# Retention half of the output projection in pieces among the attention units

### What is the reference?

```python
D_MODEL, SEQ, RET_HEADS, NSA_HEADS = 1024, 512, 4, 8

def hybrid_layer(x, ...):
    h = x @ w_in
    o_ret = jax.nn.silu(rg) * retention(rq, rk, rv, positions)               # (1, 512, 512)
    o_nsa = native_sparse_attention(nq, nkc, nvc, nks, nvs, nkw, nvw, ...)   # (1, 512, 512)
    mix = jnp.concatenate([o_ret, o_nsa], axis=-1) @ w_out                   # 1024 x 1024
    x = layer_norm(DN_ALPHA * x + mix, ln1_g, ln1_b)
    x = layer_norm(DN_ALPHA * x + memory_cross_attention(x, mem, w_xq, w_xkv, w_xo), ln2_g, ln2_b)
    y = moe(x, w_router, ...)
    return layer_norm(DN_ALPHA * x + y, ln3_g, ln3_b)

# in native_sparse_attention, for each block of 128 queries:
#   o = g0 * o_compressed + g1 * softmax(selected scores) @ v_sel + g2 * softmax(window scores) @ v_win
```

### What does the change do?

The half of the output projection that takes the retention rows (`k` = 0 to 3) is taken out of `mixed_out` and runs in 16 pieces `out_part(u)`, one behind the scores of every second attention unit. A piece is two matmuls of the program, 128x512, and two pieces make one group in `op[1]`. VectorE adds a finished group to `alpha * x` with `add_part`, and the next group waits for that. The value products of all pairs go to `op[0]`, so a pair's first value product waits for the copy of the pair before, and ScalarE makes that copy as soon as the pair is done. `mixed_out` keeps the rows `k` = 4 to 7, and its result is added with the factor 1.

```diff
--- before.py
+++ after.py
@@ -458,6 +458,7 @@
     att_scored, x_scored = sem("att_scored"), sem("x_scored")
     max_ready, exp_ready, prob_ready = sem("max_ready"), sem("exp_ready"), sem("prob_ready")
     pt_done, pt_copied = sem("pt_done"), sem("pt_copied")
+    part_done, part_added = sem("part_done"), sem("part_added")
     var_ready, std_ready = sem("var_ready"), sem("std_ready")
     ln_ready = sem("ln_ready")
     xmax_ready, xexp_ready, xprob_ready = sem("xmax_ready"), sem("xexp_ready"), sem("xprob_ready")
@@ -993,8 +994,10 @@
             pr, q, br = ATT[n]
             if n % (2 * TT) == 0:
                 take("o", OUTP, outp_free, ("nsa", pr))
+                if pr >= 1:
+                    copied(OUTP, outp_free, "nsa", pr - 1)
             pe.wait_ge(pt_copied, n + 1)
-            o = op[OUTP.no("nsa", pr) % 2]
+            o = op[0]
             g, cols = 2 * pr // HPG, slice(q * P, (q + 1) * P)
             heads = [(2 * pr + i, o[ND * i:ND * i + ND, cols]) for i in range(2)]
             if br == 0:
@@ -1006,6 +1009,23 @@
                               start=False, stop=(br == 1 and k == q))
             last.then_inc(pv_done_at(n)[0], 1)
 
+        w_out = [chunk_parts(("out", n))[0] for n in range(2)]
+
+        def out_part(u):
+
+            t, half, k0 = u // 4, u // 2 % 2, 2 * (u % 2)
+            if u == 0:
+                copied(OUTP, outp_free, "ret", RH - 1)
+                copied(TRAN, tran_free, "oret", TT - 1)
+                copied(TRAN, tran_free, "oret", TT - 2)
+            if u % 2 == 0:
+                pe.wait_ge(*chunk_loaded(("out", half)))
+                pe.wait_ge(part_added, u // 2)
+            for k in (k0, k0 + 1):
+                last = mm(op[1][:, :], mixT[:, k, t * P:(t + 1) * P], w_out[half][:, k, :], start=(k == 0), stop=(k == RH - 1))
+            if u % 2 == 1:
+                last.then_inc(part_done, 1)
+
         LAG = 2
         pe.wait_ge(mask_made, 2)
         for t in range(2):
@@ -1015,6 +1035,8 @@
         for n in range(len(ATT) + LAG + 1):
             if n < len(ATT):
                 att_scores(n)
+                if n % 2 == 1:
+                    out_part(n // 2)
             if LAG <= n < len(ATT) + LAG:
                 att_T(n - LAG)
             if n >= LAG + 1:
@@ -1033,16 +1055,13 @@
                 pe.wait_ge(tran_free[m % 2], m // 2 + 1)
 
 
-        w = [chunk_parts(("out", n))[0] for n in range(2)]
-        for n in range(2):
-            pe.wait_ge(*chunk_loaded(("out", n)))
         for b in range(2):
             pe.wait_ge(outp_free[b], (RH + NH // 2) // 2)
         def mixed_out(t):
             for n in range(2):
                 b = take("p", PROJ, proj_free, ("out", t, n))
-                for k in range(KD):
-                    last = mm(pp[b][:, :], mixT[:, k, t * P:(t + 1) * P], w[n][:, k, :], start=(k == 0), stop=(k == KD - 1))
+                for k in range(RH, KD):
+                    last = mm(pp[b][:, :], mixT[:, k, t * P:(t + 1) * P], w_out[n][:, k, :], start=(k == RH), stop=(k == KD - 1))
                 last.then_inc(proj_done, 1)
 
 
@@ -1544,7 +1563,7 @@
 
         def copy_pair(pr):
             b = take(OUTP, outp_done, outp_free, "nsa", pr)
-            nc.scalar.activation(mixT[:, 4 + pr, :], op[b][:, :], ACT.Copy).then_inc(outp_free[b], 1)
+            nc.scalar.activation(mixT[:, 4 + pr, :], op[0][:, :], ACT.Copy).then_inc(outp_free[b], 1)
 
         LAG = 2
         for n in range(len(ATT) + LAG):
@@ -1565,7 +1584,7 @@
                 if m >= 4:
                     act.wait_ge(*pv_done_at(m - 4))
                 nc.scalar.activation(PT[m % 4][:, :, cols], tp2[:, :, cols], ACT.Copy).then_inc(pt_copied, 1)
-                if m % (2 * TT) == 3 and m > 4:
+                if m % (2 * TT) == 0 and m >= 2 * TT:
                     copy_pair(m // (2 * TT) - 1)
         copy_pair(NH // 2 - 1)
 
@@ -1943,6 +1962,13 @@
                 V.tensor_scalar(v, v, rinv[:, 0, 2 * n % 8 + i:2 * n % 8 + i + 1], gate[:, q, c:c + 1], ALU.mult, ALU.mult)\
                     .then_inc(prob_ready, 1)
 
+        def add_part(o):
+
+            t, half = divmod(o, 2)
+            x = xres[:, t, half * 512:(half + 1) * 512]
+            dve.wait_ge(part_done, o + 1)
+            V.scalar_tensor_tensor(out=x, in0=x, scalar=ALPHA, in1=op[1][:, :], op0=ALU.mult, op1=ALU.add).then_inc(part_added, 1)
+
         for n in range(len(ATT)):
             q = ATT[n][1]
             dve.wait_ge(att_scored, n + 1)
@@ -1950,7 +1976,11 @@
                 .then_inc(max_ready, 1)
             if n >= 1:
                 scale_prob(n - 1)
+            if n >= 4 and n % 4 == 0:
+                add_part(n // 4 - 1)
         scale_prob(len(ATT) - 1)
+        add_part(2 * TT - 1)
+        dve.wait_ge(part_added, 2 * TT)
 
         def add_norm(which, kind, t):
 
@@ -1958,7 +1988,8 @@
                 b = PROJ.no(kind, t, n) % 2
                 wait_done(dve, PROJ, proj_done, kind, t, n)
                 half = xres[:, t, n * 512:(n + 1) * 512]
-                link(V.scalar_tensor_tensor(out=half, in0=half, scalar=ALPHA, in1=pp[b][:, :], op0=ALU.mult, op1=ALU.add))
+                link(V.scalar_tensor_tensor(out=half, in0=half, scalar=1.0 if which == 0 else ALPHA, in1=pp[b][:, :],
+                                            op0=ALU.mult, op1=ALU.add))
                 dve.sem_inc(proj_free[b], 1)
                 mark(V.bn_stats(stat[:, n, :], half))
             link()
```

### What did one profiled run look like?

How to read it: one execution, slowest core, us unless ns; L and a number is a source line. 1 busy time by engine, 2 the same in 40 slices (tenths; PEclk the granted TensorE clock), 3 DMA queues, 4 the chain that set the end, 5 groups by cost and what they waited for, 6 DMA issues and landing times.

```text
span 1281.0 us, 14076 instructions
## 1 busy us (share of the span) xinstructions
PE 1218.7 (95%) x4816; PEld 613.9 (48%) x4816; DVE 430.6 (34%) x1379; ACT 271.1 (21%) x618; POOL 136.5 (11%) x121
## 2 busy tenths in 40 slices
PE   7999999999989999999998999999898999999986
PEld 3444555675654444645553444444343444444432
DVE  4210341245643300425752322323232333232326
ACT  2101123325640100412300111111111111111113
POOL 1000000000000000000011222212121212221210
PEclk9999999998999999999998999999998999999998
DMA  9211231630000434240469799999999999999985
GB/s 349 87 66 36 66 105 66 230 125 8 2 1 1 169 137 164 99 160 33 154 237 368 267 385 404 381 382 389 396 391 396 398 389 393 399 397 391 406 294 198
DMA packets 71646, 298.37 MB, mean 233 GB/s; under 512 B 10030, under 2 KB 17326, under 8 KB 46880
## 3 DMA queue, kind: packets, MB, share of 16 engines
q1 hardware_dynamic: 55664, 255.09, 49.8%
q0 software_dynamic: 15920, 42.49, 12.0%
HBM read 280.94 MB, written 31.98 MB: 244 GB/s over the span
## 4 chain that ended last, share of the span: by engine, by line
PE 86%; DVE 5%; DMA 3%; ACT 3%; issue 3%; SPq 0%; DVEq 0%; ACTq 0%
PE proj L1236 24%; PE proj L812 13%; PE outp L1244 12%; PE proj L1045 4%; PE proj L1068 4%; PE tran L1220 3%; PE proj L1112 3%; DMA wgu<-in_w_up 3%; PE proj L915 2%; PE proj L1134 2%; PE proj L925 2%; PE tran L782 2%; PE tran L988 1%; PE outp L1005 1%; PE outp L1083 1%
## 5 line engine op out<-in xcount | busy, mean ns | idle before, releaser
L1236 PE MATMUL proj<-wgu,xgT 128*128 128x512 f32 (+1 forms) x960 | 324.5, 610 | 15.5 <-issue 12.8
L1236 PEld LDWEIGHTS proj<-wgu,xgT 128*128 128x128 f32 (+1 forms) x960 | 126.0, 167 | 182.4 <-issue 180.2
L812 PE MATMUL proj<-ring,xT 128*128 128x512 f32 (+1 forms) x448 | 186.5, 572 | 3.2 <-DMA ring<-in_w_in 2.4
L1244 PE MATMUL outp<-wdown,eactT 128*128 128x512 f32 (+1 forms) x480 | 163.7, 599 | 1.9 <-ACT eactT L1677 1.9
L812 PEld LDWEIGHTS proj<-ring,xT 128*128 128x128 f32 x448 | 84.5, 193 | 91.2 <-issue 84.8
L2218 DVE TENSOR_TENSOR eact<-egate,proj 128x256 f32<-128x256 f32 x45 | 19.0, 421 | 229.9 <-ACT egate L1671 229.9
L1244 PEld LDWEIGHTS outp<-wdown,eactT 128*128 128x128 f32 (+1 forms) x480 | 59.7, 165 | 73.2 <-issue 70.6
L713 POOL DMA_INDIRECT sum_rows<-ysb,scur x45 | 71.5, 1589 | 143.6 <-DVE ysb L2206 77.6
L707 POOL DMA_INDIRECT xg<-x_rows,gidx x47 | 48.7, 1037 | 344.9 <-issue 137.5
L1671 ACT ACTIVATE egate<-proj 128x256 f32<-128x256 f32 x45 | 17.3, 384 | 303.6 <-PE proj L1236 303.6
L2206 DVE TENSOR_SCALAR ysb<-outp,wcur 128x512 f32<-128x512 f32 x45 | 33.8, 751 | 115.1 <-PE outp L1244 115.1
(11 more groups left out here) (338 smaller groups left out, 1271.2 us busy)
## 6 DMA issues: line engine op xcount, KB each, us to landing
wgu<-in_w_gate SPq DMA_DIRECT2D x64, 1024.0 KB, 26.8
wgu<-in_w_up SPq DMA_DIRECT2D x64, 1024.0 KB, 32.3
wdown<-in_w_down SPq DMA_DIRECT2D x64, 1024.0 KB, 31.5
ring<-in_w_in SPq DMA_DIRECT2D x5, 2048.0 KB, 16.0
ring<-in_w_xkv SPq DMA_DIRECT2D x4, 2048.0 KB, 8.0
ring<-in_w_out SPq DMA_DIRECT2D x2, 2048.0 KB, 13.8
ring<-in_w_xq SPq DMA_DIRECT2D x2, 2048.0 KB, 12.3
ring<-in_w_xo SPq DMA_DIRECT2D x2, 2048.0 KB, 8.0
```

The source lines that it names most:

```text
L812: last = mm(pp[b][:, 0:W_COLS[c]], xT[:, k, t * P:(t + 1) * P], w[:, k, :], start=(k == 0), stop=(k == KD - 1))
L1236: last = mm(hps[rows, :], xgT[:, k, rows], gu[SLOT_OF[i]][:, :, k, :], start=(k == 0), stop=(k == KD - 1))
L1244: last = mm(yps[m][rows, :], eactT[:, k, rows], wdown[SLOT_OF[i]][:, k, m * 512:(m + 1) * 512], start=(k == 0), stop=(k == 1))
```

### How long did it take before?

| what | us |
|---|---|
| median of 3 runs | 1279.65 |
| lowest and highest | 1279.63, 1285.64 |
| profiled execution, its own time | 1283.17 |
| span of its trace | 1281.0 |
| TensorE busy (share of the span) | 1218.7 (95%) |
| VectorE busy | 430.6 (34%) |
| ScalarE busy | 271.1 (21%) |
| output projection L1045, 128 matmul records, busy | 55.5 |

### What was expected?

The prediction took TensorE to set the time in attention and projection. Its terms, -8.5 us idle time filled, +1.6 switches, +0.7 half clock, +0.3 waits, sum to -5.9 us; it forecast 1274.0 us, range 1269.5 to 1279.5.

### Faster or slower?

The edit saved 0.78% of the run time.

| | before | after |
|---|---|---|
| median, us | 1279.65 (5 runs, 1278.31 to 1285.64) | 1271.67 (5 runs, 1270.2 to 1273.05) |
| ratio to before, 95% interval | | 0.9922 [0.9897, 0.9947] |
| span of the profiled execution, us | 1281.0 | 1269.5 |

The kernel became 8.0 us faster by the medians, 0.6%; the ratio over all runs puts it at 0.8%.

The account below looks back on a forecast made before the run.

Parts of the forecast that it names:

- idle time filled: Attention: moved matmuls cancel at 28.4 us, so the gain can only be TensorE idle time, about 10.4 us there.
- The loop has room for a piece in every round: Attention: the scores-to-transposes loop holds one 1.8 us piece every round, against a longest wait of 1.1 us.
- the one behind the last scores: End of the attention: the copy wait behind the last scores, 0.4 us, was to remain.
- The last copy wait of 0.9 us before the projection: Between attention and projection: TensorE's wait for the last copy, 0.9 us, was to stay.
- The size of the idle time: Attention: about 8.5 us of TensorE's waits for ScalarE's copy, the exponential and VectorE's scaling was to go.
- The wait of a piece for VectorE: Attention: pieces waiting for one of VectorE's eight moved additions might cost 0.3 us in all.
- The cost of 16 more switches: Attention: 16 more switches between kinds of matmul, estimated at 0.1 us each, cost 1.6 us.
- The charge for the half clock, 0.7 us: From 285 to 295 us, clock 0.50 to 0.52: work costs double, filled idle time gains half, about 0.7 us.
- The strongest way to a slower kernel: Attention: additions and held bank lengthen VectorE's loop, pieces wait, a third of units lose; time near 1284 us; slower 0.08.
- The short projection: Output projection: VectorE gets about 7.1 us a row tile against some 6 us of work; TensorE should hardly wait.
- the gain reached the end: After the projection: the 5.9 us gain carries to the end, since the expert stage and its loads begin earlier.

### Why was the prediction right in direction and short in size?

The prediction was 1274.0 us, a gain of 5.65 us (its own terms add up to 5.9); measured were 1271.67 us, 8.0 us less than before. It had given "faster by over 0.5%", which came, a chance of 0.40, and "within 0.5%" 0.52. The mechanism was right; two of its terms were far too small, in opposite directions, and that the total came as near as it did is in part luck.

**The main cause, as forecast: idle time filled.** TensorE does the same matmuls in both kernels, so moving them gains nothing; the gain is the time in which TensorE used to wait for ScalarE's copy of the transposed probabilities, and now runs a piece. Run in one block ahead of the attention, the same 16 pieces gave 1280.81 us, ratio to before 0.9996 [0.9972, 1.0019]; spread over the units they gave 1271.67 us, ratio 0.9922 [0.9897, 0.9947]. Between the first score of the attention and the first matmul behind the output projection the spread pieces saved 9.05 us at equal clock (147.47 to 138.42 us), where the block gave 147.99 us. With the pieces spread the projection went from 57.63 to 30.16 us, 27.5 us less, and the attention from 89.84 to 108.26 us, 18.4 us more.

**The loop has room for a piece in every round: right.** The prediction said that a piece of 1.8 us covers the longest wait of 1.1 us. The waits for the PT copy went from 9.0 us in ten waits (kernel before at full clock) to 0.4 in one, the one behind the last scores, as forecast. Each round gains, though only every second has a piece: in the program's order, the chain from the scores of one unit over its maximum and exponential to the copy that the next round's transposes need spans the place of exactly one piece, in odd and even rounds alike. The last copy wait of 0.9 us before the projection stayed, also as forecast.

**The size of the idle time: too small.** The prediction took 8.5 us from the waits of one execution. That execution had some 10 us at half clock, and slow matmuls hide waits: there TensorE waited 7.7 us for the PT copy, in one at full clock 9.0. The list of waits is also a lower bound. Two rounds of the kernel before, with a transpose that waits for nothing and one that waits:

```profile
319.49 0.28 PE L979 MATMUL score<-causal_b,ident_b 128*128 128x128 bf16 x2
319.61 0.83 PE L988 MATMUL tran<-c,prob 128*128 128x128 f32 x6
321.07 0.69 ACT L1558 ACTIVATE prob<-score,nmax 128x512 f32<-128x512 f32 x1 [1.56 <-DVE nmax L1949]
321.75 0.68 ACT L1558 ACTIVATE prob<-score,nmax 128x512 f32<-128x512 f32 x1
322.02 0.28 PE L979 MATMUL proj<-causal_b,ident_b 128*128 128x128 bf16 x2
322.41 0.81 ACT L1567 ACTIVATE PT<-tran 128x768 f32<-128x768 f32 x1
323.36 0.85 PE L988 MATMUL tran<-c,prob 128*128 128x128 f32 x6 [1.06 <-ACT PT L1567]
```

The first transpose starts 0.12 us behind the start of the mask matmul ahead of it, the second 1.34 us behind it, so it lost 1.22 us where the list shows 1.06. The record of a matmul lasts past the start of the next, by 0.16 us here, and this part, and any wait shorter than it, shows as busy. The page Perfetto Trace Analysis of the Trainium skill, section "Tensor Engine Instruction (MATMUL, LD_WEIGHTS)", says that the end of a TensorE instruction is estimated and not observed; the 0.16 us agree with that. Read by starts in this way, the transposes of the kernel before at full clock start 12.2 us late in all, in the 30 rounds that have scores and transposes; the list shows 8.6 of them. With the addition out of the way, the attention took 104.36 us. Without the 28.3 us of pieces (below) that is 76.1 us against 89.84 before: 13.8 us filled, where the prediction had 8.5.

The rows show one thing more. The copy at 322.41 us takes what the transposes from 319.61 to 320.44 us wrote, but it stands in ScalarE's order behind the exponentials of a later unit, for whose maximum ScalarE sat idle for 1.56 us. So the wait that the pieces fill comes itself from an order of operations; whether another order would shorten it without any piece was not tried.

**The wait of a piece for VectorE: the step that failed.** The prediction allowed 0.3 us in all for pieces that wait for an addition, since VectorE is busy for only 54.56 of the attention's 92.30 us. Seven pieces need an addition; four of them were shown waiting 0.7 us each, and by the starts of the pieces all seven lost time, 3.9 us in all. What counted was not VectorE's load but its order. The addition's operands were ready, but it stood behind a maximum that waits for the next scores, 1.87 us in the round read, and behind a reciprocal and a scaling of 0.84 us that TensorE did not need so soon. Moving the addition ahead of the scaling alone, and still behind the maximum, took the waits away, and the same part of the kernel took 134.52 instead of 138.42 us; the whole kernel took 1266.7 us, ratio to before 0.9881 [0.9837, 0.9924]. The Trainium skill, page PSUM — Partial Sum Buffer, section "Engine vs sequencer instructions", states that the queues of ScalarE and VectorE are strictly first in, first out; the two orders agree with it.

**The cost of 16 more switches: 1.6 us forecast, about 0.9 measured.** The 0.1 us each were an estimate for which the prediction gave no row. With nothing waiting, a piece moves the next transposes by about 1.77 us (286.93 to 288.70 us in the kernel after), 28.3 us for 16, against 27.5 us by which the projection shrank.

**The sum at full clock.** 13.8 us filled, less 3.9 for the waits behind VectorE, less 0.9 for the switches, is 9.0 us. It must come out near the 9.05 measured, since the 13.8 is what is left of the measured lengths when the other two are taken off; only the 12.2 us of late transposes is a reading of its own. The prediction had 8.5 less 0.3 less 1.6. The missed gain and the missed cost took a good part of each other away.

**The charge for the half clock, 0.7 us: not a fixed part of the kernel.** The prediction took the half clock behind the first scores as given. It was there in one execution of the kernel before and absent in another, where this part was 2.8 us shorter. It was also absent with the first two gaps left open and pieces only from round 5 on. So the early gap alone does not bring it. Of the four profiled executions with that gap open, two had it, of the three with the gap filled none, nor had the one with the block of pieces ahead of the attention: whether filling the gap makes it rarer is open.

**The rest.** The strongest way to a slower kernel was that the additions and the bank held for all pairs lengthen the loop and make pieces wait. The waits came, but for 3.9 us and by the order on VectorE; the held bank cost nothing that shows: with one bank and the moved copy, but no pieces, the kernel took 1280.25 us, ratio 1.0 [0.9977, 1.0023]. The short projection did not make TensorE wait for VectorE (30.16 us, busy throughout). And the gain reached the end: from behind the projection to the end of the span it took 848.1 us before and 849.0 after, a difference within the 846.9 to 850.6 us that this part took over all profiled executions.

### What carries over to other kernels?

Independent matmuls that stand elsewhere can be had almost free where the busiest engine waits on a loop through other engines, if a piece is as long as the wait and can be put anywhere in that loop; the gain is the idle time, never the moved work. Look then at the order of the helper's queue: what the busiest engine needs next goes first, ahead of work that waits for something and of work that nobody needs yet, for here two exchanged calls were worth 3.9 us beside the 9 us of the change itself. Size idle time by distances between starts of matmuls, not by the list of waits alone, and check the granted clock of a stretch in a second execution before a difference between two traces is put down to the change.

### What did the runs show of the hardware?

TensorE's granted clock fell to half behind the first scores in two of the eight profiled executions, for about 10 and about 3 us, and not in another execution of the same code as the first of them. In both it fell behind gaps of 0.79 us before the first scores and 0.72 us before those of the third unit, and gaps as long stood at the same place in two executions in which it did not fall. The execution with 10 us at half clock took 2.8 us more over the stretch than the one at full clock. That is less than the 5.2 us of full-speed work lost (from 280 to 300 us the granted clock was 0.74 on average). One likely reason is that the slower matmuls hid waits, of which 7.7 us are listed against 9.0.
